# The first block's softmax weights normalised by a diagonal inside TensorE's turning product, with row work and copies moved between stages

## The chip, the cores and the metric

The kernel runs on one core of a Trainium2 chip, and only core 0 is used. The metric is the device time in microseconds (us) of one execution. The engines are TensorE (PE; PEld is its weight load), VectorE (DVE), ScalarE (ACT), GpSimd (POOL) and SyncE (SP); DMA queues are fed by SP, ACT and POOL. PSUM is the memory that TensorE writes, in banks.

## The reference

Two networks run one after the other on 256 tokens of 1,024 features in float32. Cut to what matters here:

```python
for l in range(2):                                   # first block
    pa, pb, pc = split(rms_norm(x, g[l]) @ w_in[l])
    y = concat(rwkv7_mixer(pa), dilated_mixer(pb), mla_mixer(pc))
    x = x + y @ w_out[l]
    x = x + swiglu(rms_norm(x, g2[l]))
# dilated_mixer and mla_mixer: o = softmax(q @ k.T * scale + mask) @ v, 4 heads each;
# mla_mixer takes rms_norm(cq) and rms_norm(ckv) first
for i in range(2):                                   # second block
    x  = x  + g1 * attention(x, ctx)
    x  = x  + g2 * peer(h(x))
    ctx = ctx + ... + cg2 * peer(h(ctx))             # first layer only
# peer: per token 8 heads x 16 experts, chosen by top-k of key scores:
#   w = softmax(scores) * gelu(u[expert] . h);  out = sum over 128 experts of w * v[expert]
```

The context stream does not depend on the first block.

## The kernel before, in words

The program is a row of **stages**. In each, every engine runs a list of its own, written out by hand, and at the end TensorE, ScalarE, VectorE and SyncE meet (L181), so a stage lasts as long as the engine that is last. Context work comes first (to 246 us on the profile's clock; its last stage is `context_queries`, which makes the expert scores of the context tokens and picks experts). Then come, for each of the two layers of the first block, the stages `in_projection`, `rwkv`, `first_attention`, `out_projection` and `feed_forward`, and then two latent layers of the second block.

**Rows.** The first block also carries the context stream's expert work. Each of its two blocks of 128 tokens needs 128 dot rows (row r: the r-th expert vector of every token, 128x1024, 512 KB, times `h_now`, L1588) and 128 value rows (L1585). GpSimd fetches a row by an indirect DMA (L1568) as soon as its place is free: four places of `ctx_ring`, four more in `ctx_more` or in a lent slot of `w_ring` in some stages. VectorE does the rows, between its own work, where `rows.take(v, n, stage)` stands. The tables `FIRST_SHARE`, `SECOND_SHARE` and `TAIL_SHARE` say how many rows belong to each stage; `take_rest` at a stage's end does what is left of its share. `weigh` turns the dots of one block into weights once its 128 dot rows are done; `WEIGH_AT` says at which tile of `feed_forward`.

**Attention.** `first_attention` has 16 units per layer, one head for 128 queries and 256 keys: scores on TensorE, row maximum on VectorE (L1076), exponential on ScalarE (L1046), masked multiply or sum (L1087), reciprocal of the row sum (L1091), multiply of the 128x256 probabilities by it (L1092), turning to keys-by-queries by two transposes on TensorE (L1011), a copy to SBUF on ScalarE (L1054), the product with the values (L1020). The scores of unit i+2 stand behind the turn of unit i in TensorE's list. Ahead of the units, VectorE rotates the dilated heads (L1227 to L1234) and normalises `cq` and `ckv`: a product with all ones spreads the sums of squares over 128 partitions, ScalarE takes the root of 128x256 and VectorE the reciprocal (L1238).

**Routing.** `Route.step` picks experts; `shift`, `route_exp` (ScalarE) and `weights` make the softmax over the 16 chosen. In `context_queries` the first six heads are done; `in_projection` of layer 0 does the last two, as work of VectorE between its tiles.

**Copies.** `context_queries` stores two sets of scores (L2257, L2258) and the context tokens (`kept_h`) to memory; `in_projection` loads `h_now` from `kept_h` at its start (L449), and VectorE waits for it.

## Time and profile before

| | |
|---|---|
| time, median of 3 runs | 2954.36 us (2951.2 to 2957.68) |
| the profiled execution: its time and its span | 2955.15 us, 2953.3 us |
| granted TensorE clock, mean share of full speed | 0.947 |

The span runs from the first to the last instruction; 1.85 us of the profiled time lie around it. In a row of the trace the first number is the start, the second the duration; brackets give the engine's idle time ahead of the instruction and what ended it.

### The profile page before, as it was taken

To read this page: it belongs to the slowest core of one execution; us is meant where nothing else is said; L and a number is where in the kernel's file an instruction comes from. 1 tells how busy PE (TensorE), PEld (TensorE's weight loads), DVE (VectorE), ACT (ScalarE), POOL (GpSimd) and SP (SyncE) were. 2 spreads that over 40 slices of the span, in tenths; PEclk is the share of its full clock that TensorE was granted. 3 is DMA by queue.
4 is the path that set the end of the run, shared out by engine and by line. 5 is a ranking of instruction groups with operands and counts; after the bars stand their busy time and mean duration, and the time that the engine had idled before them with its cause. 6 is when DMAs were issued, how large, how long until landed. Compare 5 with 4: busy or idle time off the path is not lost.

```text
span 2953.3 us, 31094 instructions
## 1 busy us (share of the span) xinstructions
PE 2477.0 (84%) x10160; PEld 1549.5 (52%) x10160; DVE 2152.1 (73%) x5384; ACT 668.0 (23%) x1834; POOL 1208.0 (41%) x1028
## 2 busy tenths in 40 slices
PE   7998757999975679998799997888787999977776
PEld 5687636888863568874444443333245444433222
DVE  3348878799786877768778879865645798787665
ACT  3421413000132310013322222322233222211111
POOL 0003645466565456644234453434401344444331
PEclk9999979999997989999899999999998999999999
DMA  8747987899999789996589999999924999999997
...
DMA packets 210098, 1029.51 MB, mean 349 GB/s; under 512 B 23472, under 2 KB 25264, under 8 KB 143632
## 3 DMA queue, kind: packets, MB, share of 16 engines
...
## 4 chain that ended last, share of the span: by engine, by line
PE 43%; DMA 28%; DVE 19%; POOL 4%; issue 3%; ACT 2%; SPq 0%; DVEq 0%; ACTq 0%; POOLq 0%; another core or an unknown queue 0%
PE ps L1392 10%; DMA own<-in_peer_uv,ctx_expert 9%; PE ps L2840 8%; DMA w_ring<-in_peer_uv,ctx_expert 6%; PE ps L1404 5%; PE ps L2600 5%; DMA low<-in_peer_uv,ctx_expert 2%; DMA qT<-in_peer_uv,ctx_expert 2%; PE ps L471 2%; DVE own L3259 2%; PE ps L1307 2%; PE ps L2272 2%; DMA ctx_ring<-in_peer_uv,ctx_expert 2%; DMA ctx_ring<-in_peer_u,ctx_expert 2%; POOL ctx_ring L1568 2%
## 5 line engine op out<-in xcount | busy, mean ns | idle before, releaser
L2840 PE MATMUL ps<-own,consts_sb 128*128 128x512 f32 x840 | 406.2, 616 | 61.3 <-ACT consts_sb L3088 61.2
L2563 POOL DMA_INDIRECT own<-in_peer_uv,ctx_expert x210 | 229.3, 1092 | 478.6 <-PE ps L2840 308.4
L1392 PE MATMUL ps<-mix,w_ring 128*128 128x256 f32 x1408 | 307.5, 382 | 15.0 <-DVE mix L412 15.0
L3259 DVE SCALAR_TENSOR_TENSOR own<-own,htok 128x1024 f32<-128x1024 f32 x210 | 255.7, 1222 | 87.8 <-DMA own<-in_peer_uv,ctx_expert 85.9
L2840 PEld LDWEIGHTS ps<-own,consts_sb 128*128 128x128 f32 x840 | 159.5, 197 | 276.0 <-issue 173.3
L1392 PEld LDWEIGHTS ps<-mix,w_ring 128*128 128x128 f32 x1408 | 270.2, 192 | 52.6 <-issue 16.1
L1568 POOL DMA_INDIRECT ctx_ring<-in_peer_u,ctx_expert x124 | 151.0, 1218 | 337.8 <-DVEq L2143 209.1
L1568 POOL DMA_INDIRECT ctx_ring<-in_peer_v,ctx_expert x147 | 188.8, 1284 | 153.7 <-DVE low L1585 121.0
L3083 ACT ACTIVATE consts_sb<-consts_sb 128x2 f32<-128x2 f32 x256 | 52.1, 203 | 832.6 <-DVE consts_sb L3242 832.5
L2840 PE MATMUL ps<-w_ring,consts_sb 128*128 128x512 f32 x384 | 189.8, 627 | 57.8 <-ACT consts_sb L3088 57.7
L2600 PE MATMUL ps<-w_ring,hT 128*128 128x512 f32 (+1 forms) x480 | 229.6, 593 | 9.6 <-ACT hT L422 4.7
L3088 ACT ACTIVATE consts_sb<-consts_sb 128x128 f32<-128x128 f32 x512 | 183.3, 395 | 153.4 <-DVE consts_sb L3250 149.3
L1585 DVE SCALAR_TENSOR_TENSOR low<-ctx_ring,ctx_weight,low 128x1024 f32<-128x1024 f32 x147 | 188.7, 1284 | 40.0 <-DMA ctx_ring<-in_peer_v,ctx_expert 29.9
L1568 POOL DMA_INDIRECT ctx_more<-in_peer_v,ctx_expert x109 | 135.6, 1244 | 119.4 <-DVE low L1585 80.0
L2840 PE MATMUL ps<-ctx_ring,consts_sb 128*128 128x512 f32 x328 | 158.2, 612 | 25.8 <-ACT consts_sb L3088 25.8
L1585 DVE SCALAR_TENSOR_TENSOR low<-ctx_more,ctx_weight,low 128x1024 f32<-128x1024 f32 x109 | 139.8, 1283 | 36.9 <-DMA ctx_more<-in_peer_v,ctx_expert 30.8
L1588 DVE SCALAR_TENSOR_TENSOR ctx_ring<-ctx_ring,h_now 128x1024 f32<-128x1024 f32 x124 | 148.2, 1223 | 20.7 <-DMA ctx_ring<-in_peer_u,ctx_expert 18.5
L2563 POOL DMA_INDIRECT w_ring<-in_peer_uv,ctx_expert x96 | 101.4, 1056 | 147.4 <-PE ps L2840 140.1
L2840 PEld LDWEIGHTS ps<-w_ring,consts_sb 128*128 128x128 f32 x384 | 73.5, 199 | 165.3 <-ACT consts_sb L3088 86.8
L3259 DVE SCALAR_TENSOR_TENSOR w_ring<-w_ring,htok 128x1024 f32<-128x1024 f32 x96 | 117.5, 1225 | 56.1 <-DMA w_ring<-in_peer_uv,ctx_expert 55.3
L2600 PEld LDWEIGHTS ps<-w_ring,hT 128*128 128x128 f32 x480 | 96.0, 204 | 111.1 <-issue 105.5
L1404 PE MATMUL ps<-act,w_ring 128*128 128x256 f32 x704 | 152.3, 380 | 0.0
...
## 6 DMA issues: line engine op xcount, KB each, us to landing
...
ctx_ring<-in_peer_v,ctx_expert POOLq DMA_INDIRECT x147, 9.8
...
```

The source lines that it names most:

```text
L471: ins = pe.matmul(m.ps[:, j % BANKS, 0:SEQ], w[:, k, c:c + P], m.hT[:, k, 0:SEQ], start=(k == 0), stop=(k == KT - 1))
L1307: ins = pe.matmul(m.ps[:, j, 0:SEQ], w[:, k, (j % 4) * P:(j % 4 + 1) * P], src[:, k, 0:SEQ], start=(k == 0), stop=(k == KT - 1))
L1392: ins = pe.matmul(m.ps[:, GU[j % 4], part * SEQ:(part + 1) * SEQ], w[:, k, (j % 2) * P:(j % 2 + 1) * P], m.hT[:, k, 0:SEQ], start=(k == 0) ...
L1404: ins = pe.matmul(m.ps[:, 2 + o // 2, (o % 2) * SEQ:(o % 2 + 1) * SEQ], w[:, kk, o * P:(o + 1) * P], b.act[:, j, :], start=(j == 0 and o % ...
L1568: pool.indirect_dma_start(out=self.slot(r), out_offset=None, in_=expert_tables(self.d)[v], in_offset=bass.IndirectOffsetOnAxis(ap=m.ctx_ex ...
L1585: v.scalar_tensor_tensor(out=m.tail_sum[blk], in0=row, scalar=m.ctx_weight[:, blk, k:k + 1], in1=m.tail_sum[blk], op0=ALU.mult, op1=ALU.ad ...
L1588: v.scalar_tensor_tensor(out=row, in0=row, scalar=1.0, in1=m.h_now[:, :], op0=ALU.mult, op1=ALU.mult, accum_out=m.ctx_dots[:, k:k + 1]).th ...
L2563: pool.indirect_dma_start(out=entry(e), out_offset=None, in_=table, in_offset=bass.IndirectOffsetOnAxis(ap=m.expert[:, blk, k:k + 1], axis ...
L2600: ins = pe.matmul(ps(banks.bank(key), 0, c1 - c0), lhs(k), w[:, k, :], start=(k == 0), stop=(k == KT - 1), skip_group_check=True)
L2840: ins = pe.matmul(taken(blk, half), m.diag[:, e % DIAGS, :], entry(e)[:, D + half * 512:D + (half + 1) * 512], start=(k == 0), stop=(k == ...
L3088: act.activation(m.diag[:, e % DIAGS, :], m.ident, ACT.Copy, scale=b.w[:, recent(e)]).then_inc(s.built, 1)
L3259: v.scalar_tensor_tensor(out=u, in0=u, scalar=1.0, in1=m.htok[:, :], op0=ALU.mult, op1=ALU.mult, accum_out=m.dots[:, recent(e)]).then_inc( ...
```

## The change

- **Attention.** The multiply L1092 goes. ScalarE scales the identity by the row's reciprocal into a diagonal (`shares`, `even`), and TensorE multiplies the unnormalised probabilities by it in a plain product, which turns and normalises at once. The sums of squares for `cq` and `ckv` are taken as columns of one number per token, root and reciprocal work on 128x4 numbers, and four products spread the result.
- **Rows.** `rwkv` takes six rows instead of three at one place and has 46 in all instead of 50; `feed_forward` of layer 0 has 106 instead of 102, and the latent layer's tail 41 instead of 37. `weigh` comes one tile later.
- **Copies.** ScalarE's queue copies `h_now` in `context_queries`; for layer 1 SP loads it in `feed_forward` of layer 0, between its weight loads. The two score stores stand ahead of the last weight pieces.
- **Routing.** All eight heads' shift, exponential and weights are now done in `in_projection` of layer 0; the six heads' go from `context_queries`.
- **One reciprocal** (`in_root`) moves from the modulation stage to the next.

What is not in the diff below are lines that name semaphores and buffers, and that place `h_now` and `early_top` in memory.

```diff
@@ -478,19 +477,18 @@
             if routing:
-                route_exp(act, s, b.top, PAIR * EARLY, PEER_HEADS)
+                route_exp(act, s, m.early_top, 0, PEER_HEADS)
...
             if routing:
...
-            v.wait_ge(s.h_in, 16)
@@ -502,11 +500,11 @@
                 elif routing:
-                    route.shift(PAIR * EARLY, PEER_HEADS)
+                    route.shift(0, PEER_HEADS)
                 rows.take(v, 3 + l, "in_projection")
...
             if routing:
-                route.weights(PAIR * EARLY, PEER_HEADS)
+                route.weights(0, PEER_HEADS)
@@ -928,7 +926,7 @@
-            rows.take(v, 3, "rwkv")
+            rows.take(v, 6, "rwkv")
@@ -1004,11 +1002,17 @@
         def turn(i):
+            if even_in_turn:
+                pe.wait_ge(s.evened, i + 1)
...
-                ins = pe.transpose(m.ps[:, SB + i % 2, k * P:(k + 1) * P], b.ex[:, i % SB, k * P:(k + 1) * P], m.ident)
+                if even_in_turn:
+                    ins = pe.matmul(m.ps[:, SB + i % 2, k * P:(k + 1) * P], b.ex[:, i % SB, k * P:(k + 1) * P],
+                                    b.shares[:, i % 2, :], start=True, stop=True)
+                else:
+                    ins = pe.transpose(m.ps[:, SB + i % 2, k * P:(k + 1) * P], b.ex[:, i % SB, k * P:(k + 1) * P], m.ident)
@@ -1053,6 +1057,12 @@
+        def even(i):
+            act.wait_ge(s.weighed, i + 1)
+            if i >= 2:
+                act.wait_ge(s.turned, i - 1)
+            act.activation(b.shares[:, i % 2, :], m.ident, ACT.Copy, scale=red(i, 2)).then_inc(s.evened, 1)
         def out(i):
@@ -1062,6 +1072,8 @@
+            if even_in_turn:
+                even(i)
@@ -1088,8 +1100,11 @@
-            link(v.reciprocal(total, total))
-            link(v.tensor_scalar(ex, ex, total, None, ALU.mult), s.weighed)
+            if even_in_turn:
+                link(v.reciprocal(total, total), s.weighed)
+            else:
+                link(v.reciprocal(total, total))
+                link(v.tensor_scalar(ex, ex, total, None, ALU.mult), s.weighed)
@@ -1234,14 +1247,13 @@
         def norm(v, link, n):
-            v.wait_ge(s.root_done, n + 1)
-            link(v.reciprocal(b.crs[:, n, :], b.crs[:, n, :]))
+            v.wait_ge(s.spread, 1)
...
-                                            in1=b.crs[:, n, :], op0=ALU.mult, op1=ALU.mult), s.normed)
-        tensor, scalar, vector = attention(m, s, b, units, heads_on_vector, heads_on_tensor, heads_on_scalar)
+                                            in1=m.ps[:, 6, n * SEQ:(n + 1) * SEQ], op0=ALU.mult, op1=ALU.mult), s.normed)
+        tensor, scalar, vector = attention(m, s, b, units, heads_on_vector, heads_on_tensor, heads_on_scalar, even_in_turn=True)
@@ -1253,10 +1265,18 @@
-            for k in range(2):
-                ins = pe.matmul(m.ps[:, 3, 0:SEQ], m.ones, b.csq[:, k, :], start=(k == 0), stop=(k == 1))
+            one = m.ones[:, 0:1]
+            for t in range(TT):
+                for k in range(2):
+                    pe.matmul(m.ps[:, 3, t:t + 1], b.csq[:, k, t * P:(t + 1) * P], one, start=(k == 0), stop=(k == 1))
+                ins = pe.matmul(m.ps[:, 3, 2 + t:3 + t], b.csq[:, 2, t * P:(t + 1) * P], one, start=True, stop=True)
-            pe.matmul(m.ps[:, 4, 0:SEQ], m.ones, b.csq[:, 2, :], start=True, stop=True).then_inc(s.sum_done, 1)
+            pe.wait_ge(s.inverted, 1)
+            for n in range(2):
+                for t in range(TT):
+                    ins = pe.matmul(m.ps[:, 6, n * SEQ + t * P:n * SEQ + (t + 1) * P],
+                                    b.crs[:, n, t:t + 1].broadcast_to([P, P]), m.ident, start=True, stop=True)
+            ins.then_inc(s.spread, 1)
@@ -1264,9 +1284,9 @@
+            act.wait_ge(s.sum_done, 1)
-                act.wait_ge(s.sum_done, i + 1)
-                act.activation(b.crs[:, i, :], m.ps[:, 3 + i, 0:SEQ], ACT.Sqrt, bias=m.const("eps"),
+                act.activation(b.crs[:, i, :], m.ps[:, 3, i * TT:(i + 1) * TT], ACT.Sqrt, bias=m.const("eps"),
@@ -1275,10 +1295,13 @@
             rope(v, link, m.rawq[:, :, :], wide(0), cosb, sinb, [b2.qb[:, :, :]])
+            v.wait_ge(s.root_done, 2)
+            link(v.reciprocal(b.crs[:, :, :], b.crs[:, :, :]), s.inverted)
             v.wait_ge(s.rope_done, 2)
...
+            norm(v, link, 1)
             v.wait_ge(s.rope_done, 3)
@@ -1340,7 +1363,7 @@
-WEIGH_AT = (1, 0)
+WEIGH_AT = (2, 1)
@@ -1371,10 +1394,16 @@
-            ring.load_to(sp, g0 + G_FIRST_END + WSLOTS, g0 + G_FF,
-                         lambda n: (s.gu_done, 2 * (n + 1)) if n < FF_TILES // 2 else (s.down_done, n - FF_TILES // 2 + 1))
+            used = lambda n: (s.gu_done, 2 * (n + 1)) if n < FF_TILES // 2 else (s.down_done, n - FF_TILES // 2 + 1)
+            if not last:
+                ring.load_to(sp, g0 + G_DOWN, g0 + G_FF, used)
+                sp.wait_ge(m.ctx_used, SLOTS)
+                sp.dma_start(m.h_now[:, :], m.kept_h[1]).then_inc(s.h_in, 16)
+            ring.load_to(sp, g0 + G_FIRST_END + WSLOTS, g0 + G_FF, used)
+            else:
+                sp.wait_ge(s.h_in, 16)
@@ -1495,9 +1524,9 @@
-    FIRST_SHARE = dict(in_projection=30, rwkv=50, attention=24, out_projection=20, feed_forward=102)
-    SECOND_SHARE = dict(in_projection=38, rwkv=50, attention=21, out_projection=27, feed_forward=113)
-    TAIL_SHARE = dict(latent=37)
+    FIRST_SHARE = dict(in_projection=30, rwkv=46, attention=24, out_projection=20, feed_forward=106)
+    SECOND_SHARE = dict(in_projection=38, rwkv=46, attention=21, out_projection=27, feed_forward=113)
+    TAIL_SHARE = dict(latent=41)
@@ -1833,9 +1862,8 @@
-            for n, root in enumerate((m.root, m.in_root)):
-                v.wait_ge(s.rooted, n + 1)
-                link(v.reciprocal(root, root))
+            v.wait_ge(s.rooted, 1)
+            link(v.reciprocal(m.root, m.root))
@@ -1956,6 +1984,7 @@
+            link(v.reciprocal(m.in_root, m.in_root))
@@ -2252,11 +2281,12 @@
-            ring.load_to(sp, g0 + NG_PQ + WSLOTS, g0, lambda n: (s.prod_done, 4 * (n + 1)))
+            ring.load_to(sp, g0 + NG_PQ + WSLOTS - 1, g0, lambda n: (s.prod_done, 4 * (n + 1)))
...
-            sp.wait_ge(s.kept, 16 * 5)
+            ring.load_to(sp, g0 + NG_PQ + WSLOTS, g0, lambda n: (s.prod_done, 4 * (n + 1)))
+            sp.wait_ge(s.kept, 16 * 6)
@@ -2327,18 +2357,16 @@
-            route_exp(act, s, b.top, 0, PAIR * EARLY)
+                        act.dma_start(m.h_now[:, :], m.htok[:, 0, :]).then_inc(s.kept, 16)
...
-            route.shift(0, PAIR * EARLY)
-            route.weights(0, PAIR * EARLY)
```

VectorE in the first `rwkv` stage, before, at the place of `rows.take` and at the stage's end (L1588 is a dot row; the last four lines are `take_rest`):

```order
L929 TENSOR_TENSOR reads<-ps,consts_sb 128x1024
L1588 SCALAR_TENSOR_TENSOR ctx_ring,ctx_dots<-ctx_ring,h_now 128x1024 x3
L934 TENSOR_SCALAR ctx_more<-ps 64x2x256 x2
...
L974 TENSOR_TENSOR mix<-yc,gt 128x512
L1588 SCALAR_TENSOR_TENSOR ctx_ring,ctx_dots<-ctx_ring,h_now 128x1024
L1588 SCALAR_TENSOR_TENSOR w_ring,ctx_dots<-w_ring,h_now 128x1024 x4
L1588 SCALAR_TENSOR_TENSOR ctx_ring,ctx_dots<-ctx_ring,h_now 128x1024 x4
L1588 SCALAR_TENSOR_TENSOR w_ring,ctx_dots<-w_ring,h_now 128x1024 x6
```

The same place after the change (the row's line is now L1617):

```order
L927 TENSOR_TENSOR reads<-ps,consts_sb 128x1024
L1617 SCALAR_TENSOR_TENSOR ctx_ring,ctx_dots<-ctx_ring,h_now 128x1024 x3
L1617 SCALAR_TENSOR_TENSOR w_ring,ctx_dots<-w_ring,h_now 128x1024 x3
L932 TENSOR_SCALAR ctx_more<-ps 64x2x256 x2
...
L972 TENSOR_TENSOR mix<-yc,gt 128x512
L1617 SCALAR_TENSOR_TENSOR w_ring,ctx_dots<-w_ring,h_now 128x1024 x2
L1617 SCALAR_TENSOR_TENSOR ctx_ring,ctx_dots<-ctx_ring,h_now 128x1024 x2
L1617 SCALAR_TENSOR_TENSOR w_ring,ctx_dots<-w_ring,h_now 128x1024 x4
```

Three rows have moved into the first place, and the stage's end has 8 rows instead of 15.

VectorE in the first attention stage before, from the second rotation's end to the first unit's last steps (L1091, L1092) and the next unit's maximum:

```order
L1234 TENSOR_SCALAR kb_0<-t_4623,consts_sb 128x512 x2
L1238 RECIPROCAL crs<-crs 128x256
L1241 SCALAR_TENSOR_TENSOR low<-low,vectors,crs 128x256 x2
...
L1238 RECIPROCAL crs<-crs 128x256
L1241 SCALAR_TENSOR_TENSOR low<-low,vectors,crs 128x256
...
L1216 TENSOR_SCALAR kr_0<-t_4623,consts_sb 128x256 x2
L1087 SCALAR_TENSOR_TENSOR ex,red<-ex,consts_sb 128x256
L1091 RECIPROCAL red<-red 128x1
L1092 TENSOR_SCALAR ex<-ex,red 128x256
L1076 TENSOR_REDUCE red<-ps 128x1
```

After:

```order
L1243 TENSOR_TENSOR qb<-t_4598 128x512
L1299 RECIPROCAL crs<-crs 128x4
L1240 TENSOR_TENSOR t_4598<-low,rope 128x512
...
L1247 TENSOR_SCALAR kb_0<-t_4598,consts_sb 128x512 x2
L1253 SCALAR_TENSOR_TENSOR low<-low,vectors,ps 128x256 x3
...
L1229 TENSOR_SCALAR kr_0<-t_4598,consts_sb 128x256 x2
L1099 SCALAR_TENSOR_TENSOR ex,red<-ex,consts_sb 128x256
L1104 RECIPROCAL red<-red 128x1
L1088 TENSOR_REDUCE red<-ps 128x1
```

The two wide reciprocals are one of 128x4 that stands ahead of the second rotation, and the multiply of `ex` by `red` is gone.

SP's queue in `context_queries` before:

```order
L2254 DMA kept_c<-cT_first 128x2048
L237 DMA w_ring<-in_weights 128x1024 x12
L237 DMA w_ring<-in_weights 128x256
L2257 DMA kept_scores<-scores_first 128x512
L2258 DMA kept_scores<-scores_first 128x512
```

After:

```order
L2283 DMA kept_c<-cT_first 128x2048
L237 DMA w_ring<-in_weights 128x1024 x8
L2286 DMA kept_scores<-scores_first 128x512
L2287 DMA kept_scores<-scores_first 128x512
L237 DMA w_ring<-in_weights 128x1024 x4
L237 DMA w_ring<-in_weights 128x256
```

The two score stores have moved ahead of the last five weight pieces.

## Rows read from the trace of the kernel before

**Rows 1.** The page: the span

```profile
span 2953.3 us, 31094 instructions
```

**Rows 2.** Chain of waits, 225 to 255: start, duration, what

```profile
235.54 0.33 SPq L237
...
238.05 0.45 SPq L2257
...
238.54 7.24 DMA kept_scores<-scores_first
```

**Rows 3.** VectorE's timeline, 236 to 247: start, duration, instruction

```profile
241.56 0.18 DVE L2141 TENSOR_SCALAR ctx_expert<-pick 128x32 uint32<-128x32 f32 x1
```

**Rows 4.** VectorE's timeline, end of first in-projection and near 764; idle time in brackets

```profile
314.86 0.19 DVE L2159 TENSOR_REDUCE tot<-top 128x2 f32<-128x32 f32 x1 [3.95 <-ACT top L2236]
...
764.14 0.28 DVE L2159 TENSOR_REDUCE tot<-top 128x8 f32<-128x128 f32 x1
```

**Rows 5.** VectorE's timeline, first rwkv stage

```profile
383.75 0.69 DVE L934 TENSOR_SCALAR ctx_more<-ps 64x512 f32<-64x512 f32 x1 [4.65 <-PE ps L712]
...
406.48 1.23 DVE L1588 SCALAR_TENSOR_TENSOR ctx_ring<-ctx_ring,h_now 128x1024 f32<-128x1024 f32 x1
...
416.79 1.22 DVE L1588 SCALAR_TENSOR_TENSOR w_ring<-w_ring,h_now 128x1024 f32<-128x1024 f32 x1
...
426.53 1.23 DVE L1588 SCALAR_TENSOR_TENSOR w_ring<-w_ring,h_now 128x1024 f32<-128x1024 f32 x1 [0.94 <-DMA w_ring<-in_peer_u,ctx_expert]
```

**Rows 6.** GpSimd's timeline, row fetches at the end of that stage

```profile
409.97 1.99 POOL L1568 DMA_INDIRECT w_ring<-in_peer_u,ctx_expert  x1 [0.30 <-issue]
...
420.37 0.94 POOL L1568 DMA_INDIRECT w_ring<-in_peer_u,ctx_expert  x1 [0.30 <-issue]
```

**Rows 7.** VectorE's timeline, the same place of the second rwkv stage

```profile
919.42 0.69 DVE L934 TENSOR_SCALAR ctx_more<-ps 64x512 f32<-64x512 f32 x1 [4.84 <-PE ps L712]
```

**Rows 8.** Busy us (instructions) in the first attention stage

```profile
core 0: us, PE busy (x) PEld busy (x) DVE busy (x) ACT busy (x) POOL busy (x), PEclk, DMA share, GB/s
...
428.00:499.00 71.00, 49.87 (x226) 37.96 (x226) 62.70 (x149) 25.33 (x76) 31.48 (x27) 0.93 0.79 285
```

**Rows 9.** VectorE's timeline, first attention stage

```profile
432.36 0.69 DVE L1227 TENSOR_TENSOR t<-low,rope 128x512 f32<-128x512 f32 x1
...
435.69 1.75 DVE L1238 RECIPROCAL crs<-crs 128x256 f32<-128x256 f32 x1
...
445.07 0.35 DVE L1092 TENSOR_SCALAR ex<-ex,red 128x256 f32<-128x256 f32 x1
...
459.42 0.42 DVE L1076 TENSOR_REDUCE red<-ps 128x1 f32<-128x256 f32 x1 [2.03 <-PE ps L1003]
```

**Rows 10.** TensorE's timeline there: two transposes, four product records

```profile
445.48 0.44 PE L1011 MATMUL ps<-consts_sb,ex 128*128 128x128 f32 x2 [1.34 <-DVE ex L1092]
...
447.48 0.61 PE L1020 MATMUL ps<-pt,low 128*128 128x128 f32 x4
```

**Rows 11.** ScalarE's timeline there: one unit's exponential

```profile
446.23 0.47 ACT L1046 ACTIVATE ex<-ps,red 128x256 f32<-128x256 f32 x1
```

**Rows 12.** The page, part 5: a ScalarE copy of 128x128 by a scale

```profile
L3088 ACT ACTIVATE consts_sb<-consts_sb 128x128 f32<-128x128 f32 x512 | 183.3, 395 | 153.4 <-DVE consts_sb L3250 149.3
```

**Rows 13.** VectorE's timeline, end of feed-forward, start of second in-projection

```profile
766.48 2.48 DVE L1476 TENSOR_TENSOR xT<-xT,ps 128x512 f32<-128x512 f32 x4 [1.51 <-PE ps L1404]
...
784.27 0.43 DVE L497 TENSOR_TENSOR low<-pad 128x256 f32<-128x256 f32 x1 [7.03 <-DMA h_now<-kept_h]
```

**Rows 14.** ScalarE's timeline, end of the second in-projection

```profile
842.17 0.38 ACT L479 ACTIVATE low<-ps 128x256 f32<-128x256 f32 x1 [3.07 <-PE ps L471]
```

**Rows 15.** VectorE's timeline, first latent layer

```profile
1435.08 2.67 DVE L1585 SCALAR_TENSOR_TENSOR low<-ctx_ring,ctx_weight,low 128x1024 f32<-128x1024 f32 x2
1444.00 0.49 DVE L2082 MAX8 val<-scores 128x8 f32<-128x128 f32 x2 [6.25 <-ACT scores L2927]
```

**Rows 16.** The page, part 6: landing time of value rows

```profile
ctx_ring<-in_peer_v,ctx_expert POOLq DMA_INDIRECT x147, 9.8
```

29 lines of the change are left out of this document (13 added, 16 removed).

## The prediction

> **What bounds the kernel now.** I began with the page for the span of 2953.3 us [rows 1]; the profiled execution took 2955.15 us, and the sum below is made against that. It is 0.8 us above the median of the three runs, 2954.36, so it needs no correction. What a run of this kernel can tell from no change is about 0.2%, 5.9 us. Since every stage ends in a meeting of the engines, I then took each stage that the change touches by itself and looked for the engine that is last there, in the chain of waits and in the engines' timelines. The reader is to see that there is no common bound: one stage ends with a store, one with VectorE's rows, one with TensorE. A cheaper instruction is worth its time only where its engine is last.
>
> **The change part by part.**
>
> *Modulation.* The moved reciprocal is VectorE's; the stage ends with SP's weight issues, and VectorE goes on with work in the next stage that TensorE's products bound. A row of the same kind costs 1.75 us [rows 9], so at worst the move gives and takes 1.75 us in two neighbouring stages. I take 0.
>
> *End of context_queries.* The chain runs through SP: weight pieces from 235.54, the stores at 238.05 and 238.54, 7.24 us until the last store has landed, and only then the meeting [rows 2]. Now five weight pieces stand behind the stores. If the stores start at 235.54, and land no faster, they land 238.05 - 235.54 = 2.5 us earlier. Landing sooner (the weight pieces compete for the same queues, and now come behind) gains no more than VectorE allows: its last routing step ends at 241.56 + 0.18 = 241.74 [rows 3], 4.0 us before the store landed (238.54 + 7.24 = 245.78). Six heads' weights no longer stand behind that step. I take the middle, -3.2 (-2.5 to -4.0). ScalarE's new copy of `h_now` must also land; it is issued before these stores.
>
> *First in-projection.* The last ScalarE exponential and three VectorE instructions grow from two heads to eight; one of the three takes 0.19 us on 32 numbers and 0.28 on 128 [rows 4], so three times 0.09 and as much for the exponential lie open at the stage's end: +0.3. The load of `h_now` there hid behind other work.
>
> *rwkv, twice.* At the place where three rows become six, VectorE today idles 4.65 us (second layer 4.84) for TensorE [rows 5, 7]. Nine rows in a line go from 406.48 to 416.79, 1.146 us each [rows 5]; three more take 3.44 and fit into the idle time, at no cost as long as their data is there. At the end of the stage VectorE alone works: 15 rows from 406.48 to 427.76 (426.53 + 1.23) [rows 5]. Eight rows without waits would end at 406.48 + 9.2 = 415.7, 12.1 earlier. But the last two need places that come free only with the first two of the eight, at 407.6 and 408.8. GpSimd issues such a fetch at 409.97, 1.2 us after that [rows 6], and a fetch issued at 420.37 [rows 6] was in at about 426.5, where its row had to wait 0.94 us [rows 5]: 6.1 us. So the last row would be in at 409.97 + 6.1 = 416.1 and done at 417.3, a gain of 10.5. If the fetch goes out 2.4 us later, behind another, the gain is 8.1. I take -10.5 for each layer, -21.0 (-16.2 to -24.2).
>
> *Attention, twice.* The stage has 62.70 us of VectorE work in 71.00, ScalarE has 25.33 [rows 8]. VectorE loses 16 multiplies of 0.35 us and two reciprocals of 1.75 [rows 9], 5.6 + 3.5 = 9.1 us. That is the most it can gain. Against it stand three things. The new small reciprocal stands at 432.36 instead of 435.69 [rows 9], so its root is asked for up to 3.3 us sooner than today's; I charge half, 1.7. Behind that wait VectorE's second rotation is queued, and for that the first scores wait. ScalarE's diagonal is not in the trace of this stage; the nearest row is a 128x128 copy by a scale at 0.395 us [rows 12]. The plain product of two halves shows as four records in 0.61 us where two transposes take 0.44 [rows 10], so every unit's turn comes 0.395 + 0.17 = 0.565 us later. Behind ScalarE's new wait for the reciprocal its copy of the unit before is queued, for which TensorE's product with the values waits; nothing of VectorE does. Behind the turn in TensorE's list stand the scores of the unit after next, and VectorE's maximum waits for those. Where VectorE waits already (2.03 us at 459.42 [rows 9]) and behind the last unit of all, that delay lies open: 1.1. In the eight units of the MLA mixer, which have longer scores and few rows between, I charge half of it, 2.3; elsewhere rows and rotations cover it. Together -9.1 + 5.1 = -4.0 a layer, -8.0 (0 to -18.2).
>
> The Trainium skill, "Perfetto Trace Analysis", section "Transposes", says that a turn should be made with the transpose and not with an ordinary matrix product, since transposes skip the arithmetic. The trace agrees on the sign, 0.44 against 0.61. By the rule alone the edit would lose 32 times 0.17, 5.4 us; but TensorE is not last in this stage, with 49.87 us busy of 71 [rows 8]; rival 1 is where this rule leads.
>
> *Feed-forward of layer 0.* Four more rows on VectorE cost 4 times 1.146 = 4.6. The only idle time left at its end is 1.51 us, for TensorE [rows 13]: +3.1 (+1.5, if more of them fill the waits of the first tiles, to +4.6). The load of `h_now` there stands in SP's queue behind a wait for the 128 dot rows, which are done in the first tiles, long before the weights behind it are due: 0; if that cover is gone, SP's weights come late by its duration.
>
> *Second in-projection.* VectorE idles 7.03 us until 784.27, for the load of `h_now` [rows 13]. Without it, it waits for ScalarE's first tile. A tile comes every 3.07 + 0.38 = 3.45 us [rows 14], of which the first may still have all ahead of it or nothing: 3.6 to 7.0 gained. I take the middle, -5.3. The other engines end at 842.17 + 0.38 = 842.55 [rows 14], so they do not stop this gain: the stage ends at 849.
>
> *Latent layer.* Six value rows instead of two stand at 1435.08. Two take 2.67, and VectorE then idles 6.25 until 1444.00 [rows 15]. Only four places serve this stage, so rows five and six are fetched when the first two are done, at 1436.4 and 1437.8. With the 9.8 us that such rows take to land [rows 16] the last is in at 1447.6 and done at 1448.9, 4.9 after 1444.00; if they land in half that, they hide. I take +3.5 (0 to +4.9), nearer to the measured landing time. The expert stream behind it starts later by as much.
>
> Sum: -3.2 + 0.3 - 21.0 - 8.0 + 3.1 - 5.3 + 3.5 = -30.6, and 2955.15 - 30.6 = 2924.5 us.
>
> **The rivals.**
>
> 1. *The diagonal takes back what it frees.* The longer way from row sum to turn delays the scores of the unit after next in all units; attention gains 0 instead of 8.0: 2932.5. For it: TensorE waits for VectorE at nearly each turn (1.34 at 445.48 [rows 10]). Against it: two units are always under way.
> 2. *Attention gains all.* VectorE's own time sets the stage to the end: -18.2 instead of -8.0, 2914.3. For it: 62.70 busy of 71.00; against it the wait at 459.42 [rows 8, 9].
> 3. *Rows in rwkv come late.* If places come free in the wrong order for six rows in a line, the three wait for data, and half of the gain goes: 2935.0. For it: the rows at the end wait for data already today [rows 5]. Against it: GpSimd gets those places earlier.
> 4. *Slower than before: units become serial.* ScalarE works in order, so a unit's diagonal stands behind the next unit's exponential, 0.47 us [rows 11]. If diagonal, exponential and the longer product all came into the open for each unit, that is 0.395 + 0.17 + 0.47 = 1.04 us for 32 units, 33 us, against a gain of 22.6 elsewhere: 2965.7. It decides from (22.6 + 5.9) / 32 = 0.89 us a unit. Against it: VectorE has 1.15 us of row work to put between most units.
>
> That the edit is not made at all is no rival; the order of instructions shows each part.
>
> **How the numbers follow.** The forecast has 0.50, rival 1 0.15, rival 2 0.12, rival 3 0.13, rival 4 0.03; 0.04 remain for a time within 0.2%, by a rwkv gain that is lost and an attention that costs some us, and 0.03 for a gain beyond rival 2. The range of 2909 to 2940 us holds rivals 1 to 3 and the bounds of rows and attention together. Faster 0.93, same 0.04, slower 0.03.
>
> **What would show it.** The rwkv stages should be 9 to 12 us shorter, with eight rows at their end; no wait for `h_now` after 777; a stall of VectorE at the small reciprocal of some 1.7 us; no attention instruction of VectorE between reciprocal and next maximum; the wait of 2.03 us near the third unit grown by about half a microsecond; feed-forward of layer 0 longer by 3; the first scores of the latent layer 2 to 5 us later against the end of its rows. The forecast is wrong if the rows of the longer line wait for data, if TensorE waits for the diagonal while VectorE is idle, or if the later stages, which are fed by transfers, give back what the first block saves.

## The result, and the profile after

The changed kernel takes 2939.69 us (median of 20 runs) beside 2957.15 us of the kernel before (20 runs): a ratio of 0.9944, with a 95% interval of 0.9935 to 0.9952. By the ratio that is 16.6 us faster (17.5 between the medians). The forecast was 30.6 us. The profiled execution's span [rows 1] is now

```profile
span 2936.8 us, 31303 instructions
```

which is 16.5 us less than the 2953.3 us before, so the two profiles hold the whole difference. Cut at the meetings of the engines (from the first instruction after one to the first after the next), it lies here:

| stage | before, us | changed, us | difference | forecast |
|---|---|---|---|---|
| up to the end of context_queries | 246.2 | 242.8 | -3.4 | -3.2 |
| in_projection, layer 0 | 69.7 | 71.5 | +1.8 | +0.3 |
| rwkv, layers 0 and 1 | 112.1, 114.3 | 101.5, 104.8 | -10.6, -9.5 | -10.5 each |
| attention, layers 0 and 1 | 71.3, 70.5 | 71.6, 72.7 | +0.3, +2.2 | -4.0 each |
| out_projection, layers 0 and 1 | 34.7, 46.8 | 33.6, 47.8 | -1.1, +1.0 | 0 |
| feed_forward, layer 0 | 238.2 | 243.9 | +5.8 | +3.1 |
| in_projection, layer 1 | 77.2 | 73.8 | -3.4 | -5.3 |
| feed_forward, layer 1 | 243.4 | 243.4 | 0.0 | 0 |
| second block | 1629.0 | 1629.5 | +0.5 | +3.5 |

These add up to -16.4. Of the 14 us that are missing, attention alone holds 10.5.

**Attention.** One line of the table by stretches, for the first layer's stage; its columns are those of [rows 8].

```profile
415.78:487.41 71.63, 55.95 (x272) 45.48 (x272) 53.72 (x132) 29.76 (x93) 34.41 (x29) 0.89 0.80 290
```

VectorE's work fell from 62.70 to 53.72 us, 9.0 less: the 9.1 counted for it [rows 8, 9] came. The stage did not get shorter, so the same 9 us now stand in VectorE's list as waits. VectorE's timeline shows them in brackets (the first line is the wait for the root):

```profile
422.48 0.18 DVE L1299 RECIPROCAL crs<-crs 128x4 f32<-128x4 f32 x1 [2.37 <-ACT crs L1289]
...
428.20 0.42 DVE L1088 TENSOR_REDUCE red<-ps 128x1 f32<-128x256 f32 x1 [0.65 <-PE ps L1001]
...
429.88 0.42 DVE L1088 TENSOR_REDUCE red<-ps 128x1 f32<-128x256 f32 x1 [1.07 <-PE ps L1001]
...
435.75 0.42 DVE L1088 TENSOR_REDUCE red<-ps 128x1 f32<-128x256 f32 x1 [2.32 <-PE ps L1001]
...
449.64 0.42 DVE L1088 TENSOR_REDUCE red<-ps 128x1 f32<-128x256 f32 x1 [3.11 <-PE ps L1001]
...
468.30 0.42 DVE L1088 TENSOR_REDUCE red<-ps 128x1 f32<-128x256 f32 x1 [0.61 <-PE ps L1001]
```

Before there was one such wait, of 2.03 us [rows 9]. Now there are 2.37 for the root, 0.65 and 1.07 for the first two units' scores, 2.32 for the third's, 3.11 for the sixth's and 0.61 for four later units. TensorE's timeline tells why (columns as before):

```profile
425.99 1.22 PE L998 MATMUL ps<-kb,qb 128*128 128x256 f32 x2 [2.12 <-DVEq L1302]
...
427.86 1.06 PE L998 MATMUL ps<-kb,qb 128*128 128x256 f32 x2
...
429.57 4.35 PE L1167 MATMUL ps<-low,w_ring 128*128 128x256 f32 x16
...
444.56 1.12 PE L1012 MATMUL ps<-shares,ex 128*128 128x128 f32 x4 [3.87 <-ACT shares L1064]
445.47 3.20 PE L1167 MATMUL ps<-low,w_ring 128*128 128x256 f32 x8
448.51 0.59 PE L998 MATMUL ps<-kb,qb 128*128 128x256 f32 x2
```

The third unit's scores come after 429.57, behind the 5.4 us of the heads' products. The sixth's, at 448.51, stand behind the third unit's turn, which waited for ScalarE's diagonal (444.56), and behind 3.2 us of more heads' products.

The scores at 425.99 also took nearly twice their usual time (1.06 us for two records, against 0.59 at 448.51). This is the granted clock (the column ahead of the DMA share): here in the changed kernel for the norm's sums, for the spreading products with the wait behind them, and for those scores:

```profile
419.86:422.70 2.84, 2.07 (x14) 1.89 (x12) 0.43 (x3) 0.71 (x3) 2.09 (x3) 0.83 1.02 369
422.70:426.00 3.30, 1.16 (x9) 0.97 (x9) 3.04 (x5) 0.98 (x1) 0.00 (x0) 0.73 1.01 402
425.99:429.99 4.00, 4.00 (x9) 3.20 (x10) 2.13 (x6) 0.56 (x2) 0.00 (x0) 0.50 1.03 418
```

In the kernel before, at the same scores:

```profile
435.66:439.66 4.00, 3.11 (x13) 2.45 (x14) 3.76 (x7) 0.49 (x2) 0.00 (x0) 1.00 1.04 420
```

0.50 is the lower of TensorE's two levels, 1.2 GHz of 2.4. Both kernels start the stage at it, after a long wait. In the changed one the clock rises in the sums, which are now one column wide, and falls back: TensorE waits 0.79 us there, works 1.16 and waits 2.12. The kernel before made sums of 256 columns at that place and waited 2.44 once. The run `old_norm`, below, takes the wide sums back and has 1.00 again at the first scores.

**rwkv.** The six rows fit: VectorE still waits 1.32 us for TensorE behind them, where it waited 4.65 before [rows 5]. The eight rows at the end run from 405.57 to 415.54 (414.31 + 1.22), 9.97 us; the last one waits 0.63 for its transfer. VectorE's timeline at the two places:

```profile
383.26 0.69 DVE L932 TENSOR_SCALAR ctx_more<-ps 64x512 f32<-64x512 f32 x1 [1.32 <-PE ps L710]
...
405.57 1.22 DVE L1617 SCALAR_TENSOR_TENSOR w_ring<-w_ring,h_now 128x1024 f32<-128x1024 f32 x1
...
414.31 1.22 DVE L1617 SCALAR_TENSOR_TENSOR w_ring<-w_ring,h_now 128x1024 f32<-128x1024 f32 x1 [0.63 <-DMA w_ring<-in_peer_u,ctx_expert]
```

**Feed-forward of layer 0.** VectorE does not wait for TensorE at the end [rows 13]; TensorE waits for it, at the square sums. The chain of waits there (start, duration, piece) goes from a row's transfer over VectorE's rows and ScalarE's squares to TensorE:

```profile
745.54 9.94 DMA ctx_more<-in_peer_v,ctx_expert
...
755.51 1.28 DVE low L1614
...
757.58 0.70 DVE xT L1505
...
758.30 0.43 ACT act L382
...
758.77 5.38 PE ps L389 x16
```

TensorE had been without work for 5.56 us (its timeline has it at 758.77), and the granted clock in the 4 us from 757 is 0.50. In the kernel before the same 16 records took less:

```profile
767.67 3.72 PE L389 MATMUL ps<-act,consts_sb 128*128 128x256 f32 x16 [1.30 <-ACT act L382]
```

So the late rows cost a second time.

**End of in_projection, layer 0.** A line that the sum did not have, on ScalarE:

```profile
311.34 1.28 ACT L2265 ACT_TABLE_LOAD   x1
312.63 0.31 ACT L2265 ACTIVATE early_top<-early_top 128x128 f32<-128x128 f32 x1
```

In `context_queries` the exponential of six heads had loaded the function table; now the first exponential is the one at the stage's end, and its 1.28 us load stands in the open there. The Trainium skill, "ScalarE: Activation LUTs", section "What ACT_TABLE_LOAD costs", gives 1283 ns for such a load, whatever the table; the trace agrees with 1.28.

**Second in_projection and latent layer.** The wait for `h_now` [rows 13] is gone, and VectorE starts after ScalarE's first tile; but the stage's rows wait longer for their transfers, 14.4 us in all beside 12.1 before. In the latent layer VectorE goes on right behind the six rows. Its timeline in the second in_projection:

```profile
771.57 0.42 DVE L495 TENSOR_TENSOR low<-pad 128x256 f32<-128x256 f32 x1 [1.57 <-ACT pad L478]
...
837.14 1.23 DVE L1617 SCALAR_TENSOR_TENSOR ctx_more<-ctx_more,h_now 128x1024 f32<-128x1024 f32 x1 [1.75 <-DMA ctx_more<-in_peer_u,ctx_expert]
```

and at the start of the latent layer, with GpSimd's two fetches for the last two rows first:

```profile
1419.71 1.93 POOL L1597 DMA_INDIRECT ctx_ring<-in_peer_v,ctx_expert  x1 [8.43 <-DVE low L1614]
1421.95 1.09 POOL L1597 DMA_INDIRECT ctx_ring<-in_peer_v,ctx_expert  x1 [0.30 <-issue]
...
1425.15 1.28 DVE L1614 SCALAR_TENSOR_TENSOR low<-ctx_ring,ctx_weight,low 128x1024 f32<-128x1024 f32 x1 [1.54 <-DMA ctx_ring<-in_peer_v,ctx_expert]
...
1427.16 1.28 DVE L1614 SCALAR_TENSOR_TENSOR low<-ctx_ring,ctx_weight,low 128x1024 f32<-128x1024 f32 x1 [0.72 <-DMA ctx_ring<-in_peer_v,ctx_expert]
1428.36 0.48 DVE L2111 MAX8 val<-scores 128x8 f32<-128x128 f32 x2
```

### The profile page after: what moved, and what is told of

Its sections match the earlier page's. It is cut to its first block, busy times and chain, and to the rows that moved or that the text cites. A ratio compares the mean times of both kernels' runs of the same rounds, so it can differ in the third digit from the quotient of the medians.

```text
span 2936.8 us, 31303 instructions
## 1 busy us (share of the span) xinstructions
PE 2489.0 (85%) x10252; PEld 1561.1 (53%) x10252; DVE 2132.3 (73%) x5345; ACT 676.0 (23%) x1864; POOL 1213.2 (41%) x1028
## 4 chain that ended last, share of the span: by engine, by line
PE 36%; DMA 28%; DVE 24%; POOL 5%; issue 4%; ACT 3%; SPq 0%; DVEq 0%; ACTq 0%; POOLq 0%; another core or an unknown queue 0%
DMA own<-in_peer_uv,ctx_expert 9%; PE ps L2868 8%; DMA w_ring<-in_peer_uv,ctx_expert 6%; PE ps L1421 5%; DVE low L1614 5%; PE ps L2628 4%; DMA low<-in_peer_uv,ctx_expert 3%; PE ps L1433 3%; DMA qT<-in_peer_uv,ctx_expert 2%; DMA ctx_ring<-in_peer_u,ctx_expert 2%; PE ps L470 2%; POOL ctx_ring L1597 2%; DVE own L3287 2%; PE ps L2302 2%; DVE ctx_ring L1617 2%
## 5 line engine op out<-in xcount | busy, mean ns | idle before, releaser
L1597 POOL DMA_INDIRECT ctx_ring<-in_peer_u,ctx_expert x126 | 164.3, 1304 | 321.2 <-DVEq L2172 209.7
L1617 DVE SCALAR_TENSOR_TENSOR ctx_ring<-ctx_ring,h_now 128x1024 f32<-128x1024 f32 x126 | 150.4, 1222 | 29.7 <-DMA ctx_ring<-in_peer_u,ctx_expert 27.2
L1614 DVE SCALAR_TENSOR_TENSOR low<-ctx_more,ctx_weight,low 128x1024 f32<-128x1024 f32 x111 | 142.4, 1283 | 38.1 <-DMA ctx_more<-in_peer_v,ctx_expert 32.0
```

The lines of the kernel that those rows point to most:

```text
L1597: pool.indirect_dma_start(out=self.slot(r), out_offset=None, in_=expert_tables(self.d)[v], in_offset=bass.IndirectOffsetOnAxis(ap=m.ctx_ex ...
L1614: v.scalar_tensor_tensor(out=m.tail_sum[blk], in0=row, scalar=m.ctx_weight[:, blk, k:k + 1], in1=m.tail_sum[blk], op0=ALU.mult, op1=ALU.ad ...
L1617: v.scalar_tensor_tensor(out=row, in0=row, scalar=1.0, in1=m.h_now[:, :], op0=ALU.mult, op1=ALU.mult, accum_out=m.ctx_dots[:, k:k + 1]).th ...
```

## The experiments

Each ran with five rounds beside the kernel before. Ratios are to the kernel before, so 0.9944 is the changed kernel. A stage's length varies by up to about 4 us between kernels with the same code in it where rows end it (rwkv of layer 0 took 98.5 to 102.5 us in the ten kernels built from the changed one). Attention's varies by up to 2 us: in the second layer it took 72.7 us in the changed kernel and 70.6 in `rows_moved`, below, with the same attention code. VectorE's timeline there shows where 1.8 of the 2.1 us lie, in the changed kernel

```profile
951.20 0.18 DVE L1299 RECIPROCAL crs<-crs 128x4 f32<-128x4 f32 x1 [3.28 <-ACT crs L1289]
```

and in `rows_moved`:

```profile
946.99 0.18 DVE L1299 RECIPROCAL crs<-crs 128x4 f32<-128x4 f32 x1 [1.49 <-ACT crs L1289]
```

The wait follows TensorE's clock: the last product ahead of the sums took 1.06 us in the one and 0.59 in the other. Stages are compared first and whole times second, and a difference of 2 us in one layer of attention is believed only where that wait does not make it.

**The two halves of the attention change, undone one at a time.** `old_norm` takes back the norm's sums, roots and reciprocals:

```diff
-            v.wait_ge(s.root_done, 2)
-            link(v.reciprocal(b.crs[:, :, :], b.crs[:, :, :]), s.inverted)
...
+            v.wait_ge(s.root_done, n + 1)
+            link(v.reciprocal(b.crs[:, n, :], b.crs[:, n, :]))
```

> The changed kernel with the norm of cq and ckv in its old form (sums by all ones, roots and reciprocals of 128x256), the diagonal kept. In the changed kernel the attention stages take 71.7 and 72.6 us, where 67 was forecast. Theory A: the new norm is what costs, because VectorE stands 2.4 and 3.3 us at the small reciprocal ahead of the second rotation, the first scores come that much later, and TensorE's granted clock falls there (0.53 in the 4 us around the first scores, 1.00 in the kernel before). Then the stages fall to about 69 and 70 here, and the whole time by about 5 us against the changed kernel. Theory B: the diagonal is what costs, and the norm gives the 3.5 us counted for it. Then the stages rise to about 75 and 76, and the time by 7.

`no_diag` takes back the diagonal:

```diff
-        ... heads_on_scalar, even_in_turn=True)
+        ... heads_on_scalar)
```

> The changed kernel with the probabilities multiplied by VectorE and transposed as before, the new norm kept. Theory A (the norm costs, the diagonal gains some 2 us a stage): the attention stages take about 74 and 75 us, and the time rises by about 5. Theory B (the diagonal's longer way to the turn costs what it frees or more, the norm gains): about 68 and 69, and the time falls by 7.

Measured: `old_norm` 0.9959 (0.9946 to 0.9972), attention 72.0 and 72.3 us against 71.6 and 72.7; `no_diag` 0.9969 (0.9954 to 0.9985), attention 73.0 and 73.4. Both theories miss. No worth of the new norm is seen, neither the 3.5 us counted nor a clear loss; the diagonal gains 1.3 and 0.7 us of the 5.6 counted. With the wait for the root taken out of each stage (2.08 and 2.40 us in `no_diag`), its gain is 1.6 in both layers. With the old norm it gains nothing at all: `old_norm` is the attention of the kernel before with the diagonal, and takes 0.7 and 1.8 us more (71.3 and 70.5 before). Whatever is taken from VectorE here, something else holds the stage.

`old_norm` also shows what the narrow sums do to TensorE. With the sums of 256 columns back, TensorE waits 1.88 us ahead of the first scores and the clock there is 1.00:

```profile
420.42:424.42 4.00, 3.11 (x13) 2.45 (x14) 3.76 (x7) 0.49 (x2) 0.00 (x0) 1.00 1.04 416
```

VectorE's waits for the first two units' scores are gone there, but the one for the sixth unit's is 3.88 us instead of 3.11.

**The wait for the root.** `recip_late` puts the small reciprocal behind the second rotation and the spreading products behind the first two units' scores.

```diff
-            v.wait_ge(s.root_done, 2)
-            link(v.reciprocal(b.crs[:, :, :], b.crs[:, :, :]), s.inverted)
             v.wait_ge(s.rope_done, 2)
             rope(v, link, m.rawk[:, :, :], wide(1), cosb, sinb, [b2.kb0[:, :, :], b2.kb1[:, :, :]])
             v.sem_inc(s.roped, 1)
...
+            v.wait_ge(s.root_done, 2)
+            link(v.reciprocal(b.crs[:, :, :], b.crs[:, :, :]), s.inverted)
```

> The changed kernel with the small reciprocal behind the second rotation, and the spreading product behind the first two units' scores, so that nothing waits for the root ahead of the first scores. Theory A: VectorE's wait for the root goes (2.4 and 3.3 us), the first scores start 2.4 us sooner, and the attention stages take about 69 and 70. Theory B, that these waits are covered by later ones: no change beyond 0.5 us a stage.

Measured: 0.9954 (0.9935 to 0.9972), attention 70.4 and 70.6, 1.2 and 2.1 us less; in the whole time no gain is seen. The waits that go are 2.37 and 3.28 us, so in both layers the stage got back all but 1.1 to 1.2 us of the wait. On average that is the 1.7 us that the forecast charged for the root.

**The clock.** `warm` gives TensorE something to do in its idle time.

```diff
+            pe.matmul(m.ps[:, 5, :], m.perm_b, flat(m.rawk[:, :, :]), start=True, stop=True)
             pe.wait_ge(s.inverted, 1)
...
             ins.then_inc(s.spread, 1)
+            for n in range(2):
+                pe.matmul(m.ps[:, 5, :], m.perm_b, flat(m.rawk[:, :, :]), start=True, stop=True)
```

> The changed kernel with three products of 128x512 into an unused bank, one after the narrow sums and two after the spreading product, in time in which TensorE is idle. Theory of the clock: TensorE then runs the first scores and the heads' products at the full granted clock, as the kernel before does there (the two units' scores in 2.4 us instead of 4.4, the heads' 20 records in 4.7 instead of 5.4), and the attention stages are 2 to 2.5 us shorter each. If the clock isn't what delays these products, or if the later waits cover it: no change, or up to 1 us longer by what the fillers overrun.

Measured: 0.9954 (0.9941 to 0.9967), attention 72.0 and 72.1. TensorE's timeline:

```profile
422.82 2.05 PE L1274 MATMUL ps<-low,consts_sb 128*128 128x512 f32 x2
...
426.37 2.83 PE L1282 MATMUL ps<-low,consts_sb 128*128 128x512 f32 x4
429.04 0.59 PE L998 MATMUL ps<-kb,qb 128*128 128x256 f32 x2
...
430.77 3.61 PE L1167 MATMUL ps<-low,w_ring 128*128 128x256 f32 x16
```

The clock did what was expected of it: the scores' records take 0.59 us instead of 1.06, the heads' 16 records 3.61 instead of 4.35. But in this execution the first layer's fillers themselves still ran at the lower level (2.05 us for the first), VectorE's wait for the root was 0.9 us longer (no more than it varies by without an edit), and the scores began 2.9 us later in the stage (13.15 us after its start instead of 10.21). In the second layer the fillers ran mostly at the upper level, VectorE's wait for the root was 2.46 us, and the waits of 0.66 and 1.06 us for the first two units' scores were gone. Still the stage took 72.1 us, because later waits took up the gain. TensorE's and VectorE's timelines at the sixth unit's scores:

```profile
968.29 1.22 PE L1012 MATMUL ps<-shares,ex 128*128 128x128 f32 x4 [3.87 <-ACT shares L1064]
969.30 3.62 PE L1167 MATMUL ps<-low,w_ring 128*128 128x256 f32 x8
972.72 1.06 PE L998 MATMUL ps<-kb,qb 128*128 128x256 f32 x2
...
974.69 0.43 DVE L1088 TENSOR_REDUCE red<-ps 128x1 f32<-128x256 f32 x1 [4.43 <-PE ps L1001]
```

Behind the wait for the third unit's diagonal, 3.87 us as in the changed kernel, the clock was at 0.50 again, and VectorE waited 4.43 us instead of 3.12. That the low clock delays the first products is shown; that their delay lengthens the stage isn't, as the sixth unit's scores take up what is gained there.

**Scores made earlier.** The waits that are left are for scores that stand behind a turn or behind the heads' products in TensorE's list, though a third bank for scores is free by then. `three_ahead` changes the order alone, for the first block:

```diff
+        pe_ahead = SB if even_in_turn else AHEAD
-        for i in range(AHEAD):
+        for i in range(pe_ahead):
             scores(i)
...
-            if i + AHEAD < N:
-                scores(i + AHEAD)
+            if i + pe_ahead < N:
+                scores(i + pe_ahead)
```

> The changed kernel with the scores of three units instead of two made ahead in TensorE's list of the first block's attention: unit 2 ahead of the heads' products, unit i+3 ahead of the turn of unit i. Theory C: VectorE's freed time goes into waits for scores that stand behind a turn, which now waits for ScalarE's diagonal, and behind the heads' products (2.32 and 3.11 us for two units, 0.61 for four others). Then these waits go and each attention stage falls from 71.7 and 72.6 to 63 to 66 us, the whole time by 13 to 17 us against the changed kernel. Rival: TensorE's own work or the start of the stage is the bound (55.95 us busy of 71.7); then the waits come back at other units and the stage falls by less than 3 us.

Measured: 0.9906 (0.9889 to 0.9923), attention 68.1 and 65.6 us, 3.5 and 7.1 less. The expectation of 63 to 66 is met in the second layer only; in the first, VectorE waited 1.14 us for a row's transfer, TensorE's last products behind it took 1.22 us instead of 0.71, and the granted clock over the stage was 0.83, against 0.89 in the changed kernel. In time it is 11 us under the changed kernel, where 13 to 17 were expected. VectorE's wait for the third unit's scores fell to 0.58 and 0.68 us, and those for the sixth and the four later units are gone; those for the root and the first two units, which the order does not touch, stayed.

```profile
413.04:481.13 68.09, 57.52 (x272) 47.05 (x272) 53.76 (x132) 29.41 (x92) 34.59 (x30) 0.83 0.84 313
```

`before_ahead` is the kernel before with this order alone (the condition reads `between` there).

> The kernel before with only three units' scores ahead in the first block's attention. In it VectorE has 62.7 us of work in 71.3 and waits for scores once a layer, 2.03 us. Theory C: only that wait goes, the stages fall by 1.5 to 2.5 us each, the time by 3 to 5 us; so the order alone isn't what makes the combined version fast. Rival: the order alone gives 5 us or more a stage.

Measured: 0.9989 (0.9977 to 1.0001), attention 69.7 and 69.4, 1.6 and 1.0 less. VectorE has no wait left in that stage but the one at its start, so the order alone is worth the old 2.03 us wait and no more; the whole time cannot be told from that of the kernel before.

**Everything together.** `combo` has three units ahead, the late reciprocal and four value rows moved from layer 0's feed-forward to layer 1's:

```diff
-CTX_TAILS = (30, 24)
+CTX_TAILS = (34, 24)
...
-    FIRST_SHARE = dict(..., out_projection=20, feed_forward=106)
-    SECOND_SHARE = dict(..., out_projection=27, feed_forward=113)
+    FIRST_SHARE = dict(..., out_projection=20, feed_forward=102)
+    SECOND_SHARE = dict(..., out_projection=27, feed_forward=117)
```

> Three units ahead, the small reciprocal behind the second rotation, and the four rows moved. If the three gains add up: attention stages of 62 to 65 us, feed-forward of layer 0 at 238, the whole time 20 to 25 us under the changed kernel, near 2917. If they share one bound, TensorE's products at the start of attention: not more than three units ahead and rows moved together.

Measured: 0.9892 (0.9877 to 0.9906), attention 64.2 and 64.4 us and layer 0's feed-forward 238.2, as expected; the whole time is 15 us under the changed kernel, not 20 to 25. `combo_no_diag` is the same with the multiply on VectorE and the transposes.

> The combined version (three units ahead, small reciprocal behind the second rotation, four rows moved) with the probabilities multiplied by VectorE and transposed again. It tells what the diagonal is worth once VectorE's waits for scores are gone. Theory C: VectorE is then last, so its 16 multiplies of 0.385 us, start to start, come back nearly in full: the attention stages rise from 64.3 and 64.5 to about 69 to 70.5 us, the time by some 10 us. Rival: the diagonal's way stays the bound, the stages stay within 1.5 us.

Measured: 0.9895 (0.9877 to 0.9914), attention 70.1 in both layers. The stage of the first layer in `combo`:

```profile
414.35:478.60 64.25, 52.97 (x272) 43.30 (x272) 53.68 (x132) 29.74 (x92) 34.64 (x29) 0.94 0.84 321
```

and in `combo_no_diag`:

```profile
417.46:487.54 70.08, 51.62 (x240) 40.49 (x240) 59.37 (x148) 24.83 (x77) 33.68 (x29) 0.89 0.82 300
```

VectorE's work differs by 5.7 us, the stage by 5.8, and by 5.6 in the second layer. In both kernels VectorE waits about 7 us, all but 0.3 us of it in the first 22 us of the stage. So with the scores early and the new norm the diagonal is worth all it takes off VectorE, and with them late 1.3 and 0.7 us. The two profiled spans, 2917.6 and 2929.4, differ by 11.8, as the two stages do; but these are the fastest of five executions and the slowest of six, the medians (2923.2 and 2927.3) are 4.1 apart, and the ratios cannot be told apart. So the 5.8 is shown for the stage, not for the whole time.

`old_norm_ahead` has three units ahead and the four rows moved, with the old norm.

> Three units ahead and the four rows moved, with the norm of cq and ckv in its old form. It tells the price of the new norm once VectorE's waits for scores are gone: if VectorE is then last, its 3.5 us of wide reciprocals come back in full, and both attention stages are 3 us longer than in the version with the small reciprocal behind the rotation. If TensorE is last, no difference.

Measured: 0.9877 (0.9859 to 0.9895), attention 65.7 and 66.3, 1.5 and 1.9 us longer than in `combo`, where 3 were expected if VectorE is last. The new norm is worth about half of its 3.5 us then; in time the two versions cannot be told apart. Both beat the kernel before by 32 to 36 us and the changed kernel by 15 to 20.

Attention's lengths in both layers (us), with the moved rows left aside, as they belong to other stages:

| norm, weights normalised by | scores two units ahead | three units ahead |
|---|---|---|
| old, VectorE's multiply | 71.3, 70.5 (before) | 69.7, 69.4 (`before_ahead`) |
| old, diagonal | 72.0, 72.3 (`old_norm`) | 65.7, 66.3 (`old_norm_ahead`) |
| new, VectorE's multiply | 73.0, 73.4 (`no_diag`) | 70.1, 70.1 (`combo_no_diag`) |
| new, diagonal | 71.6, 72.7 (changed) | 64.2, 64.4 (`combo`) |

In the last column the new norm has its reciprocal late. The diagonal is worth 5.8 and 5.6 us there with the new norm and 3.9 and 3.1 with the old (with waits of 0.43 and 1.11 us for a row's transfer in these), and the new norm is worth something only with the diagonal.

**The rows.** `rows_only` is the kernel before with only the rows' part of the change.

> The kernel before with only the rows moved as in the change: six rows at the place in rwkv, 46 in it, 106 in feed-forward of layer 0, 41 in the latent layer, weights one tile later. By the stages of the changed kernel: rwkv 10 us less in each layer, feed-forward of layer 0 5 to 6 us more, the latent layer 0 to 1 more, in all about -14 us. If the gain of the change came from elsewhere: less than 8 us.

Measured: 0.9953 (0.9937 to 0.9968), 14 us: rwkv -10.2 and -10.7, feed-forward of layer 0 +8.6, where 5 to 6 were expected: two rows near its end wait 1.26 and 1.29 us for their transfers, one in the changed kernel 0.49. The first latent layer took 4.3 us more, where 0 to 1 was expected; it varies by more than that between kernels with the same code. Nearly all that the change gives is in these few numbers of the tables.

`rows_moved` is the changed kernel with the four rows given to layer 1 (the edit shown under `combo`).

> The changed kernel with four value rows of the first context block moved from layer 0 to layer 1, so that feed-forward of layer 0 has 102 rows and that of layer 1 has 117. If layer 0's stage is 243.9 instead of 238.2 us because VectorE is late by its rows, and TensorE's clock falls while it waits at the end (16 records of the sums of squares in 5.37 us instead of 3.72), the stage falls by 5 to 6 us, and layer 1's rises by no more than 0.5, since VectorE idles there: whole time -5. Rival: rows are limited by their transfers, and layer 1's stage or the latent layer takes the same time more: no change.

Measured: 0.9914 (0.9897 to 0.9930); layer 0's feed-forward 238.2, 5.8 less, layer 1's 247.2, 3.8 more, where 0.5 at most was expected. By these two stages the move gives 1.9 us; the rest of the ratio's distance to 0.9944 isn't explained by it. TensorE's timeline at the end of layer 0's stage shows the clock's part:

```profile
758.37 3.72 PE L389 MATMUL ps<-act,consts_sb 128*128 128x256 f32 x16 [1.30 <-ACT act L382]
```

The same records take 3.72 us instead of 5.37 when TensorE has waited 1.30 instead of 5.56. `best` is `combo` with four dot rows given to layer 0's out-projection instead, so that the weights can come a tile earlier again (`WEIGH_AT`).

```diff
-                    rows.take(v, 2, "out_projection")
+                    rows.take(v, 3 if rows.l == 0 and 2 <= j < 6 else 2, "out_projection")
...
+    FIRST_SHARE = dict(..., out_projection=24, feed_forward=102)
```

> Three units ahead, the small reciprocal behind the second rotation, and four dot rows moved from feed-forward of layer 0 into out-projection of layer 0, whose VectorE waits 1.18 us for TensorE at five of its eight tiles (one row takes 1.147). Theory: they are free there, so out-projection stays within 1 us of 33.4, feed-forward of layer 0 falls to 238.2 and feed-forward of layer 1 stays at 243.4, unlike in the version that gave layer 1 the rows (247.7): 4 us less than the combined version, near 0.988 of the kernel before. Rival: the rows wait for their transfers in out-projection, or TensorE's clock falls in it, and it takes 3 to 5 us more.

Measured: 0.9899 (0.9883 to 0.9916); out-projection 39.7, 6.1 more than 33.6; feed-forward 238.7 and 243.5, as expected. The second in_projection took 79 us, where it took 71 to 75 in the changed kernel and the others built from it; one row there waited 4.57 us for its transfer. The rival was right, as VectorE's timeline in the out-projection shows:

```profile
504.08 1.23 DVE L1618 SCALAR_TENSOR_TENSOR ctx_more<-ctx_more,h_now 128x1024 f32<-128x1024 f32 x1 [2.45 <-DMA ctx_more<-in_peer_u,ctx_expert]
...
507.23 1.23 DVE L1618 SCALAR_TENSOR_TENSOR ctx_ring<-ctx_ring,h_now 128x1024 f32<-128x1024 f32 x1 [1.92 <-DMA ctx_ring<-in_peer_u,ctx_expert]
```

The four rows were in time for VectorE and not for their transfers: a row costs a stage its VectorE time or its transfer, whichever the stage is short of.

## Why the prediction was wrong

**Where it was right.** The end of `context_queries`: the stage itself became 4.0 us shorter (-3.2 forecast), and what ends it now is VectorE's routing, the bound that the forecast named. Both `rwkv` stages, -10.6 and -9.5 beside -10.5, with the eight rows done in 9.97 us where the sum had 10.8 (406.48 to 417.3); the last row waited for its transfer, as the sum had it, though for less. Feed-forward of layer 1, 0. So `rwkv` gave its gain by the mechanism that the forecast described.

**The step that failed: what covers attention's waits.** The gain on VectorE was 9.0 us a layer beside 9.1; the charge against it was 5.1 and measured 9.3 in the first layer and 11.2 in the second. VectorE's waits grew by 9.9 us in the first layer. In the order of the sum, with the first layer's numbers where none is named:

- The root, charged at 1.7, made VectorE wait 2.37 us in the first layer and 3.28 in the second. Taking the wait away gave back 1.2 and 2.1 (`recip_late`), so this charge was right in size.
- The delay of the turn was charged at 0.565 us in the open at one wait and behind the last unit, and at half of it in eight units. The wait for the sixth unit grew by 1.1, and the four waits of 0.61 add 2.4, beside 2.3 charged for the eight units: this part was nearly right in size.
- What the sum left at nothing ("elsewhere rows and rotations cover it") are the scores of the first three units, 4.0 us of waits. The third unit's stand behind the heads' products, and VectorE now reaches them 2.32 us early; before, its own wide reciprocals and the multiply filled that time. The first two units' came late (0.65 + 1.07 us) at the lower clock, since the work that had kept TensorE busy was made narrow; whether these two lengthen the stage is open, as `warm` and `old_norm` lose them and gain nothing.

So the sum's overlap was wrong, and not its prices: the time that VectorE saves is not free, as it ends at scores that TensorE's list makes late. `three_ahead` shows it. The order of the scores alone takes 3.5 and 7.1 us off the changed kernel's stages, and only 1.6 and 1.0 off those of the kernel before.

The text also misread TensorE's list: behind the turn of unit i stand the scores of unit i+3, not i+2. VectorE works them off a unit later, which is why most units showed no wait. The rule of the Trainium skill that the forecast weighed ("Perfetto Trace Analysis", section "Transposes") has the sign of the instruction right (0.60 to 0.71 us against 0.44), but the loss of the stage came from elsewhere: with the same plain products, `combo` gets 5.8 us out of the diagonal.

**Feed-forward of layer 0**, +3.1 forecast, +5.8 measured. The rows' own price was right; the step missed that TensorE, now waiting 5.56 us instead of 1.30, drops its clock and makes the last sums 1.65 us slower. Three waits of 0.46 to 0.49 us near rows, which the kernel before did not have, account for about the rest.

**First in_projection**, +0.3 forecast, +1.8 measured: a table load of 1.28 us came with the moved exponential. **Second in_projection**, -5.3 forecast, -3.4 measured: VectorE started 5.5 us sooner, as forecast, and its rows waited 2.4 us longer for transfers; the difference is within what this stage varies by. **Latent layer**, +3.5 forecast, +0.5 measured for the whole second block. The term that was too large is the landing time: rows five and six were worked on 5.4 and 5.2 us after their fetches began, against the 9.8 taken from the profile's page, a median over many rows. So the last row came 9.0 us after the first began (1427.16 after 1418.16), where the sum had 12.5, and the next scores were 1.4 us late and not 4.9. The stage's whole length does not decide it, as the first latent layer took 837 to 843 us in the kernels with these rows and 837 and 839 in the two without. These three parts are read from the traces; no run undoes one of them alone. Only the first is clear of what a stage varies by: that in_projection took 71.5 to 71.9 us in every kernel built from the changed one, and 69.6 to 69.7 in the three without its routing.

Two of the named rivals came true in part: "the diagonal takes back what it frees" in the changed kernel, where the delay behind the turn makes 3.5 of the 9.9 us, and "attention gains all" once the scores were earlier.

## What to carry to other kernels

Before taking work off the engine that looks busiest, write down for each place which other engine's result it will reach early, and move that result forward in the other list in the same edit: here the diagonal was worth 1.3 and 0.7 us of the two stages without this and 5.8 and 5.6 with it. Count for each piece of work that is made narrower or moved away what it kept going, a clock or a loaded table. A row of prefetched work that is moved costs either the engine's time or the transfer's, and a stage has room only if both are idle.

## What the runs showed that had not been expected

- TensorE's clock went to the lower level at two places that the change made: behind narrow sums and idle times of 0.79 and 2.12 us (behind wide sums and 2.44 us it stayed at 1.00), and behind an idle time of 5.56 us. It cost 4.40 us instead of 2.48 for two units' scores (four groups of records: 1.22 and three times 1.06, against 0.70, 0.60 and twice 0.59), and 5.37 instead of 3.72 for sixteen records of sums.
- Making work for TensorE in such a gap raised the clock for the products behind it, and the stage gained nothing: in the first layer that work ran at the lower level itself and delayed the scores, in the second the clock fell again in the next gap, of 3.87 us.
- Where TensorE's clock rises early or late in the same code, a wait behind it changes: VectorE's for the root was 1.49 us in one kernel and 3.28 in another.
- Stages that end with rows differ by some 4 us between kernels with the same code in them, more than the change of many an instruction.
